# Encoder step on eight cores: every second tile of the MLP is loaded through ScalarE's queue in place of SyncE's

**Profile.** One profiled execution on the slowest core, in us unless ns is written; L12 is line 12 of the kernel. 1 busy time (PEld: TensorE's weight loads), 2 busy tenths in 40 slices (PEclk: granted clock), 3 DMA queues, 4 the chain that ended last, 5 costly groups with the idle time before them and its releaser, 6 DMA issues.

```text
span 965.7 us, 14895 instructions; the slowest of 8 cores (961.5 to 965.7 us)
## 1 busy us (share of the span) xinstructions
PE 916.5 (95%) x6307; PEld 539.1 (56%) x6307; DVE 367.6 (38%) x770; ACT 280.1 (29%) x566; POOL 21.3 (2%) x55
## 2 busy tenths in 40 slices
PE   6999999999999999999999999999988898889887
PEld 5988788777778888888884433232222222222222
DVE  6988855675576454546455010111100100010001
ACT  7766654546446343434333110101000100010000
POOL 1010100000000000000000000000000000000000
PEclk9999999999999999999999999999999999999999
DMA  8877762656546345305169999999999999999995
GB/s 261 267 230 215 168 177 83 132 178 151 153 142 154 95 129 182 89 1 174 55 214 339 339 341 336 335 339 342 333 338 338 339 338 338 337 337 343 338 336 196
DMA packets 58803, 230.12 MB, mean 238 GB/s; under 512 B 7008, under 2 KB 7648, under 8 KB 39280
## 3 DMA queue, kind: packets, MB, share of 16 engines
q1 hardware_dynamic: 57168, 225.01, 71.8%
q0 software_dynamic: 1280, 3.93, 2.9%
q10 hardware_dynamic: 288, 0.22, 0.1%
HBM read 227.31 MB, written 1.83 MB: 237 GB/s over the span
## 4 chain that ended last, share of the span: by engine, by line
PE 63%; DMA 33%; DVE 2%; ACT 1%; SPq 0%; issue 0%; POOL 0%; DVEq 0%; ACTq 0%
PE psum L661 31%; DMA raw_x<-in_mlp 21%; PE psum L907 12%; PE psum L679 6%; DMA raw_a<-in_mlp 4%; DMA raw_m<-in_mlp 3%; DMA raw_w<-in_mlp 3%; PE psum L664 3%; PE psum L643 3%; PE psum L770 1%; PE psum L768 1%; PE psum L750 1%; PE psum L752 1%; DVE w_lo L1337 1%; PE psum L759 1%; DMA raw_a<-in_proj 1%
## 5 line engine op out<-in xcount | busy, mean ns | idle before, releaser
L661 PE MATMUL psum<-x_parts,w_hi 128*128 128x512 f32 x896 | 279.8, 393 | 0.2 <-DVE k_T L1486 0.2
L1337 DVE TENSOR_TENSOR w_lo<-raw_a,w_hi 128x512 fp32r<-128x512 f32 (+1 forms) x228 | 153.8, 684 | 137.4 <-ACT w_hi L1040 137.0
L1040 ACT ACTIVATE w_hi<-raw_a 128x512 fp32r<-128x512 f32 (+1 forms) x228 | 140.5, 624 | 204.8 <-PE psum L661 166.6
L661 PEld LDWEIGHTS psum<-x_parts,w_hi 128*128 128x128 f32 x896 | 165.7, 188 | 33.0 <-DVE k_T L1486 0.4
L661 PE MATMUL psum<-x_parts,w_lo 128*128 128x512 f32 x448 | 175.0, 391 | 0.0
L907 PE MATMUL psum<-raw_x,xn_T 128*32 128x512 f32 x792 | 90.0, 595 | 6.7 <-DMA raw_x<-in_mlp 6.4
L661 PEld LDWEIGHTS psum<-x_parts,w_lo 128*128 128x128 f32 x448 | 84.1, 188 | 18.2
L1320 ACT ACTIVATE hid<-relu 128x512 f32<-128x512 f32 x16 | 10.1, 630 | 267.8 <-DVE relu L1772 267.6
L1772 DVE TENSOR_SCALAR relu<-psum,rstd 128x512 f32<-128x512 f32 x16 | 11.7, 751 | 178.6 <-PE psum L907 177.9
L907 PE MATMUL psum<-raw_x,hid_T 128*32 128x512 f32 x624 | 71.4, 595 | 7.3 <-DMA raw_x<-in_mlp 7.1
L907 PEld LDWEIGHTS psum<-raw_x,xn_T 128*32 128x32 f32 x792 | 23.6, 109 | 69.5 <-issue 47.0
(11 more groups left out here) (324 smaller groups left out, 919.5 us busy)
## 6 DMA issues: line engine op xcount, KB each, us to landing
raw_x<-in_mlp SPq DMA_DIRECT2D x58, 1024.0 KB, 34.7
raw_a<-in_proj SPq DMA_DIRECT2D x224, 256.0 KB, 4.9
raw_a<-in_mlp SPq DMA_DIRECT2D x27, 1024.0 KB, 33.9
raw_w<-in_mlp SPq DMA_DIRECT2D x12, 1024.0 KB, 34.0
raw_m<-in_mlp SPq DMA_DIRECT2D x12, 1024.0 KB, 33.8
raw_x<-in_core SPq DMA_DIRECT2D x9, 1024.0 KB, 13.2
raw_g<-in_mlp SPq DMA_DIRECT2D x6, 1024.0 KB, 34.5
raw_r<-in_mlp SPq DMA_DIRECT2D x6, 1024.0 KB, 35.9
```

Source lines behind the costliest of these rows:

```text
L661: last = nc.tensor.matmul(one_bank(u), stationary, x[:, k, 0:SEQ], start=start, stop=stop)
L1040: nc.scalar.activation(w_hi[:, s % 4, 0:n_], raw_quarter(s)[:, 0:n_], ACT.Copy).then_inc(hi_ready, 1)
L1337: nc.vector.tensor_tensor(w_lo[:, s % 4, 0:n_], raw_quarter(s)[:, 0:n_], w_hi[:, s % 4, 0:n_].bitcast(f32), ALU.subtract).then_inc(lo_read ...
```

**Old kernel.**

| what | value |
|---|---|
| median of 3 runs | 967.93 us (967.59 to 969.93) |
| the profiled execution's own time | 967.45 us |
| its span (slowest core) | 965.7 us |
| spans of the 8 cores | 961.5 to 965.7 us |
| granted TensorE clock, all cores | 0.999 to 1.0 |
| PE busy | 916.5 us, 95% |
| ScalarE busy | 280.1 us, 29% |
| mean DMA rate over the span | 238 GB/s |

**Computes.**

```python
D_MODEL = 2048
D_FF = 4 * D_MODEL
SEQ, DEC_SEQ = 512, 32          # tokens of the prompt and of the running stream

def layer(x, l, p, past):
    ...
    x = x + jnp.concatenate([att, ml], axis=-1) @ p['w_out']
    hn = rms_norm(x, p['norm2_w'])
    x = x + jnp.square(jax.nn.relu(hn @ p['w_up'])) @ p['w_down']
    return x, (...)
```

**Change tried.** Of the tiles b = 44 to 150, those with an odd b (53 of 152 tiles) are issued by ScalarE, into the same slots, behind the same wait and with the same semaphores. SyncE issues the others as before, and the last tile, b = 151. ScalarE's loop over the groups of squares becomes a loop over the MLP's tiles: at step i it issues tile 24 + i + 20, if that is one of its own, once PE has used the tile that has the slot; and when a group of UP has ended with the step before, it first does that group's four squares.

```diff
--- before.py
+++ after.py
@@ -478,6 +478,21 @@
 
         block = ctx.enter_context(nc.Block())
 
+        def tenant_used(eng, b):
+
+            if b < MLP_AT and MIX[b][0] != ROWS:
+                eng.wait_ge(direct_done, DIRECT.index(MIX[b]) + 1)
+            elif not signals_by_block(b):
+                eng.wait_ge(b_used, used_count(b))
+            elif b < MLP_AT:
+                eng.wait_ge(proj_done, 4)
+            else:
+                eng.wait_ge(up_done, 4 * MLP[b - MLP_AT][1] + 4)
+
+        def from_act(b):
+
+            return MLP_AT + RING_B <= b < B_TILES - 1 and b % 2 == 1
+
         @block.sync
         def _(sp):
             def load_quarter(s):
@@ -509,22 +524,11 @@
                 else:
                     sp.wait_ge(quarter_done, A_QUARTERS)
 
-            def tenant_used(b):
-
-                if b < MLP_AT and MIX[b][0] != ROWS:
-                    sp.wait_ge(direct_done, DIRECT.index(MIX[b]) + 1)
-                elif not signals_by_block(b):
-                    sp.wait_ge(b_used, used_count(b))
-                elif b < MLP_AT:
-                    sp.wait_ge(proj_done, 4)
-                else:
-                    sp.wait_ge(up_done, 4 * MLP[b - MLP_AT][1] + 4)
-
             def load(b):
                 if b < RING_B:
                     first_free(slot_of(b))
                 else:
-                    tenant_used(b - RING_B)
+                    tenant_used(sp, b - RING_B)
                 src = wcore[b] if b < MLP_AT else wmlp[b - MLP_AT]
                 if b == B_TILES - 1:
 
@@ -548,7 +552,8 @@
                 if s in BETWEEN_QUARTERS:
                     load(BETWEEN_QUARTERS[s])
             for b in range(len(BETWEEN_QUARTERS), B_TILES):
-                load(b)
+                if not from_act(b):
+                    load(b)
             for g in range(4):
                 sp.wait_ge(y_ready, g + 1)
                 sp.dma_start(y_out[:, g * BLOCK:(g + 1) * BLOCK], x2[:, g * BLOCK:(g + 1) * BLOCK]).then_inc(stored, 16)
@@ -1311,13 +1316,21 @@
             act.wait_ge(ssq_joined, 1)
             rsqrt([(rstd2[:], psum[:, 4, 0:4])], D_MODEL, rstd2_ready)
 
-            for f in range(GROUPS):
-                for g in range(4):
-                    act.wait_ge(relu_ready, 4 * f + g + 1)
-                    if f:
-
-                        act.wait_ge(hidT_done, 4 * (f - 1) + g + 1)
-                    nc.scalar.activation(hid[:, g * BLOCK:(g + 1) * BLOCK], relu[:, g % 2, :], ACT.Square).then_inc(hid_ready, 1)
+            def square(f, g):
+                act.wait_ge(relu_ready, 4 * f + g + 1)
+                if f:
+
+                    act.wait_ge(hidT_done, 4 * (f - 1) + g + 1)
+                nc.scalar.activation(hid[:, g * BLOCK:(g + 1) * BLOCK], relu[:, g % 2, :], ACT.Square).then_inc(hid_ready, 1)
+
+            for i, (kind, f, k) in enumerate(MLP):
+                if i and MLP[i - 1][0] == UP and MLP[i - 1][2] == KT - 1:
+                    for g in range(4):
+                        square(MLP[i - 1][1], g)
+                b = MLP_AT + i + RING_B
+                if from_act(b):
+                    tenant_used(act, b - RING_B)
+                    act.dma_start(raw(b), wmlp[b - MLP_AT]).then_inc(raw_loaded[slot_of(b)], 16)
 
         @block.vector
         def _(dve):
```

**Effect.** Run time went up by 1.7%.

The changed kernel takes 984.76 us (median), the kernel before 968.03 us: the ratio is 1.0166, with a 95% interval of 1.015 to 1.0181. It is 16.7 us slower. All eight cores are slower alike: their spans were 961.5 to 965.7 us and are 977.6 to 982.3 us.

The account below looks back on a forecast made before the run. Weight loading was taken as the bound, with the last byte still near 956 us; PE ending about 23 us after it instead of 5 gives 17 us more: 984 us, range 966 to 996.

Parts of the forecast that it names:

- The bound: From 700 us on, loading the MLP's weights binds at 337 to 338 GB/s, DMA share 1.00; the change removes no byte.
- Equal shares: In the MLP's loads, SyncE's and ScalarE's queues were assumed to share the DMA engines equally; no size given.
- When the lag arises: After the rstd at 586.85 us, ScalarE's tiles 45, 47, 49 overtake SyncE's backlog while PE waits for even ones.
- SyncE held by its own queue: Before the change, SyncE runs about eleven tiles ahead of PE, nine of twenty slots free, held by its queue.
- The advance of the odd tiles: In the MLP's stream, odd tiles land soon after their slot is free, eight or nine ahead of need.
- The sum: At tile 131, 37 us of loads remain against PE's 56 plus 4: PE ends 23 us after them, not 5.
- The rival: Deeper combined backlog or two active rings raise the load rate 1.5% over 370 us: 963 us; chance of faster 0.08.
- ScalarE's work: In ScalarE's loop over the MLP's tiles, its squares and its issues stay off the path, adding no time.

**Why the prediction was right, and which terms were off.**

The main cause of the loss is the order of arrival, and no rate. The two queues together load at 337 GB/s, where one alone loaded at 338, and while both have work each gets about half of it. SyncE's queue held a backlog of tiles that PE needed next; ScalarE's was empty, so its tiles, needed 20 tiles later, landed within 17 us of their issue while SyncE's took 59 us. PE waited for the even tiles with the odd ones lying ready, and at the end it stood with a stock of work that the loads had long delivered: it ended 18.1 us after the last byte, where it had ended 3.6 us after it. With only the last ten odd tiles moved to ScalarE's queue the kernel took 983.49 us against 964.63 us, more than the full 16.7 us; with the first 27 moved it took 965.49 us.

**The bound.** I said that the loads bind this stretch, at 338 GB/s, and that the change leaves the rate alone. Right: 337 GB/s after it, at a DMA share of 0.99 to 1.00. The Trainium skill says in "DMA: Bandwidth & Descriptors", section "Issuing engines are not separate DMA queues", that transfers issued by several engines run on the same 16 DMA engines and interleave. The rate of this trace agrees.

**Equal shares.** I assumed that the two queues share equally. Right where it can be read: from 616.27 to 651.54 us SyncE's queue delivered a tile in 5.9 us, where one takes 3.1 us alone, and ScalarE's tiles 51 to 61 landed 6.3 us apart in that time. The Trainium skill, "DMA: Bandwidth & Descriptors", section "Queues, rings and completion order", has each DMA engine take packets in turn from the queues that have work; with packets of like size that would give equal shares, and this interval agrees.

**When the lag arises.** I said that the first tiles of ScalarE's queue overtake SyncE's backlog, with PE waiting for SyncE's tiles meanwhile. Right: 18.4 us of waits between 608 and 652 us, and PE 27.3 us later than before at the tile of slot W that it reached at 658.08 us before the change. (Another 5.7 us of this are three tiles whose records lasted longer at a lower clock; without them the waits would have been longer.)

**SyncE held by its own queue.** I said that SyncE, only eleven tiles ahead with nine slots free, is held by its queue. The trace after bears it out, if not by a test of its own: with half of the tiles, SyncE issues them 20 ahead (tile 64 at 654.38 us, right after PE's last record of tile 44 at 654.32 us), and many of its issue rows last 0.33 us, where they lasted some 3 us each.

**The advance of the odd tiles.** Eight or nine odd tiles ahead of need, I said. It was a bit less: they land 59 - 17 = 42 us ahead, and at one odd tile per 6.2 us that is seven. When PE had used tile 131, at 924.3 us, the odd tiles 133 to 145 had landed, and of the others only tile 132. With ScalarE issuing 12 tiles ahead in place of 20 the kernel took 8.0 us more, where I had expected 9 to 13, for the same reason.

**The sum.** I said that 12 tiles would still be on their way at that moment, which is right. Three terms were mis-sized. I gave PE 60 us from tile 131 to the end, by 20 tiles of 2.78 us and a wait of 4 us. It took 53.8 us (924.3 to 978.07 us): 2.78 us is how long one tile's records last, but unhindered tiles follow each other in 2.59 us (the last 16 take 978.07 - 936.69 = 41.4 us), and the wait was 1.87 us. So PE ended 18.1 us behind the last byte and not 23. Before the change it ended 3.6 us behind it and not 5. And the last byte, which I left where it was, came 2.4 us later, at 960.0 in place of 957.6 us. These two are of different cores, the slowest of each run; in the mean of all eight the last tile landed only 1.1 us later (956.2 and 957.3 us). The sum of the measured terms is (18.1 - 3.6) + 2.4 = 16.9 us; the forecast was 17 us, and the kernel took 16.7 us more. The mechanism gives the size of the loss, but that the number came so close is in part luck: the first of the three made the difference 4.9 us too large, the other two made it 1.4 and 2.4 us too small.

**The rival.** A higher rate from a deeper common backlog, for 963 us, did not come: the rate was 0.3% lower, if anything.

**ScalarE's work.** That its squares and issues stay off the path was right. From 576 us on PE waits for nothing but loads in the changed kernel, and with ScalarE issuing 27 tiles in the middle of its squares the kernel lost 0.9 us.

**What remained with six tiles ahead.** With ScalarE's tiles issued only six ahead of PE the kernel still took 3.0 us more. Its trace says where most of it lies. A tile of ScalarE's queue took 16 us to land, and six tiles are 6 x 2.6 = 16 us of PE's work, so the odd tiles had no advance at all: PE waited for them, while the even ones had landed some 6 us before their use. In the mean of the eight cores PE ended 5.2 us after its last tile had landed, against 3.0 us before the change and 17.9 us with all odd tiles issued 20 ahead. (The 3.6 and 18.1 us above are counted on the slowest core, from the end of the loads' rate, some half a microsecond earlier.) That is 2.2 of the 3.0 us; the rest stays open. A distance between 6 and 12 was not tried.

Why the last ten tiles alone cost 18.9 us, 2.2 us more than all 53, no run took apart. Those ten landed 11 us after their issue in place of 17, which is an estimated one odd tile more of advance, or 2.6 us of PE's work.

**What to carry to other kernels.**

Where loads bind, a second queue need not add bandwidth (here 337 against 338 GB/s), but it changes the order: a queue with a short backlog overtakes one with a long backlog, so what is needed last can arrive first. Look for the time from issue to landing per queue; when one queue's tiles land in 17 us and the other's in 59 us, buffers are full of data that is early. Such a lag costs nothing in the middle of a stream bound by loads, since the consumer gives it back if it is faster than the loads and the order is restored in time (54 tiles were enough here); what is left of it at the last byte is the loss. If two queues are wanted, limit how far the emptier one may run ahead: 6 tiles in place of 20 took back 13.7 of 16.7 us here. Too short a distance errs to the other side: at 6 tiles the consumer waited for the second queue's tiles.

**What the runs showed of the hardware beyond that.**

The granted clock of TensorE fell while PE waited for loads: 0.91, 0.91 and 0.83 in the three windows from 600 to 660 us after the change, and 0.77 in one window of the kernel with the first 27 odd tiles moved; in the kernel before it was 1.00 from 600 to 700 us. The 24 records of a tile then lasted 5.35 us at worst in place of 2.78 us, about twice, as at the lower of the two levels, 1.2 in place of 2.4 GHz. By the trace it cost next to nothing: each of the slow tiles was followed by a wait for the next load (1.01, 1.43 and 0.75 us), which the full clock would, by that trace, only have made longer, and the kernel with the clock at 0.77 was 0.9 us slower in all.

A tile of the emptier queue took 16 to 18 us to land, whether it was issued 20, 12 or 6 tiles ahead of PE. With one odd tile per 6.2 us that is, by estimate, between two and three tiles under way in that queue on average. Only a part of the time is spent behind other tiles of the same queue. In the kernel with the last ten odd tiles moved, ScalarE issued its tiles 7 to 13 us apart, and still one took 11 us to land, where half of the engines' rate would bring it in 6.2 us:

```profile
raw_x<-in_mlp ACTq DMA_DIRECT2D x5, 1024.0 KB, 11.2
```

What the other 5 us are, no run here shows.
